# Local attention's values in a key bank, an earlier copy of one turned key, and cache scores that wait per column block

### What does this kernel compute?

```python
SEQ, DEC_BATCH, DEC_SEQ = 512, 8, 8
N_ATT_HEADS, HEAD_DIM, WIN_MAX = 8, 64, 2048
DIL_PATTERNS = ((128, 1), (512, 4), (2048, 16))

# prompt tokens: keys of the same prompt
o_a = combine_dilation_groups([dilated_attn_strided(q_a, k_a, v_a, w, d) for (w, d) in DIL_PATTERNS])
# sampled tokens: cached keys and their own
k_ext = jnp.concatenate([cache_win_k[l].astype(k_a.dtype), k_a], axis=1)
v_ext = jnp.concatenate([cache_win_v[l].astype(v_a.dtype), v_a], axis=1)
o_a = combine_dilation_groups([dilated_attn_gather(q_a, k_ext, v_ext, w, d) for (w, d) in DIL_PATTERNS])

# each pattern, in short
s = jnp.einsum('bihd,binhd->bhin', q, kg).astype(F32) * (Dh ** -0.5)
s = s - alibi_slopes()[:, None, None] * (dil * n).astype(F32)
p = jnp.exp(s - m[..., None])
o = jnp.einsum('bhin,binhd->bihd', p, vg.astype(F32)) / jnp.swapaxes(l, 1, 2)[..., None]
```

### What was edited?

`att_values` writes to bank 7 for even units and to bank 0 for odd ones, instead of bank 6, and `att_out` reads there. The next local scores wait only for the copies of the turned probabilities. Since banks 0 and 7 also take turned keys, there are waits in both directions: odd units' values wait for the copies of keys 0, 2 and 4, and keys 1 and 8 wait for the copies of earlier values. The first column block of cache scores waits for the even keys up to 6 and odd keys up to 3, the second for keys up to 7. ScalarE copies key 7 ahead of the local exponentials, no longer behind them.

```diff
     OUT_BANKS = (4, 5, 6, 7)
+    VALUES = (7, 0)
...
                 if u:
-                    pe.wait_ge(ao_done, u)
+                    pe.wait_ge(pt_ev, 2 * u)
...
                 pe.wait_ge(pt_ev, 2 * u + 2)
+                if u % 2 and u < NU - 1:
+                    pe.wait_ge(kt_ev[0], (u + 1) // 2 * HC + 3)
                 for j in range(qb + 1):
                     for e in range(2):
                         h = 2 * q + e
-                        last = pe.matmul(half(m.bank[ABANK[1]], e)[:, :P], z[VA][:, j, h * HD:(h + 1) * HD],
+                        last = pe.matmul(half(m.bank[VALUES[u % 2]], e)[:, :P], z[VA][:, j, h * HD:(h + 1) * HD],
...
                         pe.wait_ge(kt_ev[c % 2], stored)
+                    if n and c == 1:
+                        pe.wait_ge(ao_done, 2 * n - 1)
+                    if n and c == 8:
+                        pe.wait_ge(ao_done, 2 * n)
...
-                        pe.wait_ge(kt_ev[par], n * HC + (4 if j < 2 else HC))
+                        pe.wait_ge(kt_ev[par], n * HC + ((4, 2), (4, 4), (HC, HC))[j][par])
...
                 att_store(2 * i + 1)
+                store_key(i + 1, 7)
                 att_exps(2 * i + 2)
-                for c in (7, 9):
-                    store_key(i + 1, c)
+                store_key(i + 1, 9)
...
-                dve.tensor_copy(m.ht[:, NP + q, qb * P:(qb + 1) * P], m.bank[ABANK[1]][:, :P]).then_inc(ao_done, 1)
+                dve.tensor_copy(m.ht[:, NP + q, qb * P:(qb + 1) * P], m.bank[VALUES[u % 2]][:, :P]).then_inc(ao_done, 1)
```

### What does the profiler show before the change?

How to read it: one execution, slowest core, us unless ns; L and a number is a source line. 1 busy time by engine, 2 the same in 40 slices (tenths; PEclk the granted TensorE clock), 3 DMA queues, 4 the chain that set the end, 5 groups by cost and what they waited for, 6 DMA issues and landing times. The chain is left out here.

```text
span 1054.8 us, 14333 instructions
## 1 busy us (share of the span) xinstructions
PE 880.2 (83%) x5710; PEld 623.6 (59%) x5710; DVE 525.9 (50%) x867; ACT 349.7 (33%) x636; POOL 134.7 (13%) x153
## 2 busy tenths in 40 slices
PE   8999999988887876999997788799349997878780
PEld 7888888876665555887786665588323442323230
DVE  5576458825656564546465464542643442223234
ACT  5434223425545544656443343433100110000010
POOL 2000027810000000006023000001011111111000
PEclk9999999999999997999999799899659998989895
DMA  8222042457787649124140364744657999999947
GB/s 279 80 81 80 1 121 98 190 170 264 301 285 274 240 143 367 39 75 166 56 170 15 125 235 162 231 188 190 275 189 311 422 419 420 421 420 422 420 172 277
DMA packets 73239, 231.86 MB, mean 220 GB/s; under 512 B 22353, under 2 KB 22993, under 8 KB 58705
## 3 DMA queue, kind: packets, MB, share of 16 engines
q1 hardware_dynamic: 64048, 220.33, 55.0%
q0 software_dynamic: 4608, 9.45, 2.4%
q10 hardware_dynamic: 4512, 1.12, 0.5%
HBM read 219.47 MB, written 18.74 MB: 226 GB/s over the span
## 5 line engine op out<-in xcount | busy, mean ns | idle before, releaser
L2438 PE MATMUL bank<-gate_up,slot_rows_t 128*64 128x512 f32 x512 | 128.7, 660 | 26.0 <-DMA gate_up<-w_exp_up 24.1
L2438 PEld LDWEIGHTS bank<-gate_up,slot_rows_t 128*64 128x64 f32 x512 | 42.5, 151 | 110.1 <-issue 78.0
L2643 DVE TENSOR_TENSOR slot_rows_t<-bank,g_moe 128x512 f32<-128x512 f32 x32 | 20.7, 686 | 150.6 <-PE bank L2432 150.6
L403 PE MATMUL bank<-in_wh,in_hth 128*128 128x512 f32 x224 | 89.0, 398 | 1.1 <-DVE in_htl L323 1.1
L405 PE MATMUL bank<-in_wh,in_htl 128*128 128x512 f32 x224 | 87.4, 390 | 0.0
L404 PE MATMUL bank<-in_wl,in_hth 128*128 128x512 f32 x224 | 87.3, 390 | 0.0
L1410 PE MATMUL bank<-mid_wh,mid_hth 128*128 128x512 f32 x160 | 63.7, 398 | 5.5 <-DVE mid_wl L1576 5.5
L2452 PE MATMUL bank<-down,hidden_t 128*64 128x512 f32 x256 | 58.5, 597 | 8.4 <-issue 7.3
L2596 ACT ACTIVATE swish<-bank 128x256 f32<-128x256 f32 x16 | 6.1, 384 | 176.7 <-PE bank L2438 176.7
L1411 PE MATMUL bank<-mid_wl,mid_hth 128*128 128x512 f32 x160 | 63.0, 394 | 0.0
L1413 PE MATMUL bank<-mid_wh,mid_htl 128*128 128x512 f32 x128 | 50.4, 394 | 0.0
(11 more groups left out here) (365 smaller groups left out, 1849.4 us busy)
## 6 DMA issues: line engine op xcount, KB each, us to landing
gate_up<-w_exp_gate SPq DMA_DIRECT2D x32, 1024.0 KB, 22.3
gate_up<-w_exp_up SPq DMA_DIRECT2D x32, 1024.0 KB, 24.9
down<-w_exp_down SPq DMA_DIRECT2D x32, 1024.0 KB, 23.1
in_w<-w_in SPq DMA_DIRECT2D x6, 2048.0 KB, 8.2
k_part<-cache_win_k SPq DMA_DIRECT2D x24, 512.0 KB, 5.3
v_part<-cache_win_v SPq DMA_DIRECT2D x24, 512.0 KB, 5.8
k_part<-cache_win_k SPq DMA_DIRECT2D x8, 1024.0 KB, 9.6
v_part<-cache_win_v SPq DMA_DIRECT2D x8, 1024.0 KB, 8.5
```

Source lines behind the costliest of these rows:

```text
L403: pe.matmul(o, hi, wh[b % 2][:, c, :], start=(c == 0), stop=False)
L2438: last = pe.matmul(bank[64 * h:64 * h + 64, :], B.xt[k % 2][:, c, 64 * h:64 * h + 64], B.gu[k % 3][h][:, :, c, :], start=(c == 0), stop=(c ...
```

### What were the times without the change?

| what | value |
|---|---|
| median of the runs | 1055.97 us |
| the profiled execution: time / span | 1056.65 us / 1054.8 us |
| PE busy | 880.2 us (83%) |
| DVE busy | 525.9 us (50%) |
| ACT busy | 349.7 us (33%) |
| mean granted TensorE clock | 0.927 of full speed |
| chain that ended last, largest shares | SPq L2377 9%; PE bank L2438 5%; SPq L2381 3% |

### What did the forecast say?

TensorE, VectorE and ScalarE hand one block of scores round, none full, so that ring sets the pace. Savings of 5.5 + 1 + 2.1 = 8.6 us led to a forecast of 1047.4 us, range 1043.5 to 1051.5.

### Faster or slower?

Run time went down by 1.1%.

The changed kernel took 1043.78 us (median of 5 runs, 1041.23 to 1047.47) against 1055.66 us before (5 runs, 1053.54 to 1056.0): ratio 0.9893, 95% interval 0.9867 to 0.9919. That is 11.9 us less between the medians and 11.3 us by the ratio. Timed again on another occasion, beside other runs of the kernel before, it took 1046.31 us against 1053.84 us: ratio 0.9934, interval 0.9909 to 0.9958, so 7.5 us less between the medians and 7.0 us by the ratio. The mean of the two ratios is near 0.991, or 9 us.

A forecast was written before the change was run, and what follows sets the result against it.

The forecast's parts named there:

- TensorE's waits going away: In the loop's ring of engines, TensorE's idle time ahead of local and cache scores shrinks, giving 8.6 us.
- Local scores no longer wait for the copy of the values: Ahead of the local scores, 7.1 us in 14 waits vanish; 5.5 us counted, plus 1 us for first periods.
- 1 us to the first period: Ahead of the local scores, 1 us more gained in the first periods, which lie ahead of the profile view.
- this limit: While blocks are small, cache-score maximum (1.55 us) and long exponential hold VectorE and ScalarE; of 7.1 us only 5.5 counts.
- Cache scores sooner by key 6: Ahead of the cache scores, waiting only for VectorE's key 6 saves 0.3 us a period, 2.1 us in seven.
- Nothing later takes it back: After the loop, next stages' weight loads start on events of this stage or later and move with it.
- A slower TensorE in the new rhythm: In the loop, slow transposes in seven periods cost 9.4 us, about 1057 us; slower by over 0.3% given 0.03.

### Why was the forecast right, and which of its terms missed?

The forecast was 1047.4 us (range 1043.5 to 1051.5), 8.6 us less than before, by TensorE's waits going away. The measured main cause is that one. The loop, from the start of the first cache scores to the start of the last local scores, takes 145.04 us before and 136.32 after where the granted clock is full, 8.7 us less. About three quarters of it come from TensorE no longer standing still ahead of the local scores, the rest from cache scores that start sooner. The first measured median, 1043.78 us, lies 3.6 us below the forecast and only 0.3 us inside its range; the second, 1046.31, lies 1.1 us below.

1. **Local scores no longer wait for the copy of the values: forecast 6.5 us, measured 6.2.** With the values in banks 7 and 0, which else hold turned keys, and nothing else changed, the loop took 140.5 us, or about 138.8 without its one stretch at the lower clock, against 145.0. End to end that kernel was 6.2 us faster (interval 4.0 to 8.3). The copy itself takes 0.29 us; as the thing waited for it cost 0.47 us in most half periods (a half period runs from one product with the values to the next): 0.39 us of wait, and 0.07 us because the next scores also lost the chance to start in the tail of the products before them. About 0.3 us was lost again in one set of cache scores, which took 2.67 us instead of 2.36 at full clock; it is longer in every trace with the values in the key banks, and why is not shown.

2. **Where those 6.2 us lie was partly missed.** The forecast gave 1 us to the first period, in which TensorE stood still for 2.15 us. The gain there was 0.06 us (its half period went from 10.74 to 10.68 us at full clock). A wait of 1.27 us in the second period gave 0.06 as well (9.87 to 9.81). Behind these two waits the local scores do start sooner, but the maximum and the long exponential of the cache scores still lead the chain. In the second period of the changed kernel:

```profile
264.05 1.55 DVE L1224 TENSOR_REDUCE win_stat<-window_scored 128x1 f32<-128x1344 f32 x1
...
264.51 0.49 PE L941 MATMUL bank<-ka_t,qa_t 64*128 64x128 f32 x4
...
265.64 1.42 ACT L1118 ACTIVATE window_probs<-window_scored,win_stat 128x1344 f32<-128x1344 f32 x1 [1.55 <-DVE win_stat L1224]
...
265.95 1.94 PE L982 MATMUL bank<-ident,k_part 128*128 128x128 f32 x16 [0.36 <-DVE ht L1199]
...
267.82 1.05 ACT L1110 ACTIVATE window_k_t<-bank 128x512 f32<-128x512 f32 x2
...
268.45 0.66 PE L982 MATMUL bank<-ident,k_part 128*128 128x128 f32 x4 [0.56 <-ACT window_k_t L1110]
```

   The scores at 264.51 gain next to nothing: ScalarE works on the cache's exponential until 267.05, then on the local ones, and only then copies key 1, for which key 5 waits, since the two share a bank. The forecast named this limit and took 1.6 us off the other waits for it, which was too much: it gave them 5.5 us, and they gave about 6.1. The two errors, 0.9 us too much and 0.6 too little, largely cancel, and that was luck.

3. **Cache scores sooner by key 6: forecast 2.1 us, measured 2.3.** The cache scores used to wait for turned key 7, which ScalarE copies. With only that copy moved ahead of the exponentials and the waits split by column block, the loop took 144.3 us, or about 142.8 without its one stretch at the lower clock, against 145.0. Per period it was 0.19 us with small blocks and 0.43 with the largest. The forecast took one late period for all seven. It also spoke of two edits as one: each of them alone gives the whole of it, since with either the scores wait only for VectorE's key 6. With key 7 copied behind the exponentials again, the loop stayed at 136.4 us; with the waits together again, the cache scores started at the same distance behind the local ones as in the whole change in six of seven periods, and the seventh held a pause of TensorE that no wait explains. The 7.5 us that TensorE still waits there are VectorE copying key 6 behind the two maxima.

4. **Nothing later takes it back: held within the noise of those stages, but for one wait that grew.** From the last local scores to the first product of the experts it took 394.1 and 390.6 us in two traces before and 395.4 and 395.2 in two traces after. The experts took 230.4 and 230.2 us in the first trace of each. Right behind the loop, though, TensorE waits for the DMA of the last cached values, and this wait did not shrink with the rest: the products with them began 8.7 us behind the last local scores in both traces before, and 9.6 and 9.8 us behind in the two after. By the end of the stage (its last product ended 15.1 and 14.8 us behind those scores, and 14.9 and 16.3 after) stretches at the lower clock in all four traces cover the difference.

```profile
390.80 3.62 PE L1024 MATMUL bank<-v_part,window_probs_t 128*32 128x128 f32 x80 [2.03 <-DMA v_part<-cache_win_v]
```

5. **A slower TensorE in the new rhythm: it did not come. What was missed is that the trace before held it.** Both traces of the changed kernel have full clock in the loop. The forecast read 4.23 us against 2.89 for 24 transposes as a risk ahead. It was a cost in hand: in that trace the granted clock stood at 0.65 in the first period and at 0.59 in one later set of cache scores (4.01 instead of 2.36 us), at the lower of the two levels, 1.2 against 2.4 GHz, for most of it. A second trace of the same kernel had neither, and its loop was 3.3 us shorter. So the 12.0 us between the loops of the first two traces hold 3.3 us of clock beside the 8.7. How much of it is in the 11.9 us between the first medians is not shown, as only one run of each was traced; the second comparison gave 7.5 us between the medians. The first of the two stretches came after TensorE had been busy for 3.52 of 6.60 us, the second after 1.66 of 3.80, and in the second trace the same stretches (3.49 of 6.60 and 1.65 of 3.80) were followed by full clock. The Trainium skill, "TensorE: Matmul & The Clock Gate", section "What's actually happening", says that the monitor behind the clock runs free of the kernel, so that the point of a change varies between runs. The traces agree, and go further, in that a low stretch came in one and not in the other: the same half period took 12.30 us in one and 10.74 in the other.

6. **What stays open.** The traces were not all taken on the same chip, so chip and execution are not told apart as the source of the low stretches. The first period ran slow in two of the three traces that keep the values in the score bank, and in none of the five with the values in a key bank. That would fit the 2.15 us pause ahead of it being gone, and would be worth 1.6 us each time it is avoided, but eight traces do not settle it. Low stretches elsewhere in the loop came with either bank.

The change of banks is also what the Trainium skill, "Perfetto Trace Analysis", section "Matmuls", asks for: rotate independent groups of matmuls through different PSUM banks, so that the evacuation of one overlaps the matmuls of the next. The trace agrees: the scores at 309.09 us run beside the copy at 309.20.

### What carries over to other kernels?

Where a small copy out of a bank stands between two groups of matmuls, moving it to a bank that is free at that time is worth the wait as the trace shows it plus the lost overlap (0.39 and 0.07 us here, for a copy of 0.29), but only in periods where TensorE leads the chain; where another engine works through a long operation, a wait of 2.15 us can be worth 0.06. Before summing a gain from two traces, look at the granted clock of the stretches that differ, and trace the same kernel twice: here over a quarter of the difference between the first two loops was clock. A transfer that the shortened stretch does not start sooner can take a part back: here a DMA wait of about 1 us behind the loop. Of two edits that aim at the same wait, try each alone; one of them may do nothing.

### What did the hardware show that was not expected?

- TensorE's clock fell in a loop in which it never stood still for more than 2.2 us at a time, and in one trace of a kernel and not in the next: 24 transposes took 4.23 or 2.88 us, a set of cache scores 4.01 or 2.36.
- One unchanged kernel took from 1049.7 to 1058.4 us in 19 runs beside the experiments. Two traces of it differ by 7.0 us of span, 3.3 us of it in the loop.
- In one trace TensorE paused for 1.67 us in the middle of products that had nothing to wait for; 2.8 us were lost in that half period, the clock's fall behind the pause included. A 16 KB fetch of instructions had begun 0.6 us ahead of the pause, about 4 to 6 us later in the period than in the two traces of the whole change; that it caused the pause is not shown.
